# Conditioning products in column groups, key conversions of branch B moved into branch A

**Trace summary.** One profiled execution on the slowest core, in us unless ns is written; L12 is line 12 of the kernel. 1 busy time (PEld: TensorE's weight loads), 2 busy tenths in 40 slices (PEclk: granted clock), 3 DMA queues, 4 the chain that ended last, 5 costly groups with the idle time before them and its releaser, 6 DMA issues.

```text
span 1848.3 us, 30124 instructions
## 1 busy us (share of the span) xinstructions
PE 1777.5 (96%) x11062; PEld 1688.2 (91%) x11062; DVE 944.8 (51%) x2290; ACT 645.1 (35%) x1253; POOL 588.8 (32%) x335
## 2 busy tenths in 40 slices
PE   7899999999989998999999999999999999999996
PEld 2688999999979887779999999999999999999996
DVE  1657888899156765555655532323333232323234
ACT  4445566641255555453312240304040303121212
POOL 1421222224776651112322222323222333223330
PEclk9899999999999998999999999999999999999998
DMA  9230224242442235653341111111111111111102
GB/s 337 86 69 25 65 93 110 89 132 82 127 124 73 72 77 145 169 150 121 123 167 56 35 46 46 46 46 36 43 45 45 45 39 40 45 45 45 45 34 97
DMA packets 179321, 153.47 MB, mean 83 GB/s; under 512 B 20240, under 2 KB 162016, under 8 KB 178688
## 3 DMA queue, kind: packets, MB, share of 16 engines
q1 hardware_dynamic: 165968, 132.85, 24.8%
q10 hardware_dynamic: 13280, 19.64, 2.9%
HBM read 127.34 MB, written 25.19 MB: 83 GB/s over the span
## 4 chain that ended last, share of the span: by engine, by line
PE 82%; DVE 5%; DMA 4%; ACT 3%; SPq 2%; POOL 2%; issue 1%; DVEq 0%; POOLq 0%; ACTq 0%
PE psum L889 66%; PE psum L1195 3%; PE psum L1222 2%; PE psum L1186 2%; PE psum L1085 2%; PE psum L1045 2%; PE psum L984 1%; DMA q_raw<-zT_scratch 1%; POOL q_hl L805 1%; DMA ada_w<-in_w_ada 1%; DMA w_raw<-in_w_out 1%; DMA ada_c<-in_w_ada 1%; DVE u_lo L2123 1%; PE psum L930 1%; PE psum L1164 1%
## 5 line engine op out<-in xcount | busy, mean ns | idle before, releaser
L889 PE MATMUL psum<-h_hi,w_hi 128*128 128x362 f32 (+2 forms) x1392 | 458.2, 329 | 2.5 <-DVE h_lo L2101 1.6
L889 PE MATMUL psum<-h_lo,w_hi 128*128 128x362 f32 (+2 forms) x1392 | 457.9, 329 | 0.0
L889 PE MATMUL psum<-h_hi,w_lo 128*128 128x362 f32 (+2 forms) x1392 | 457.4, 329 | 0.0
L761 POOL CAST w_hi<-w_raw 128x1024 fp32r<-128x1024 f32 x112 | 125.7, 1123 | 1009.4 <-PEq L893 863.4
L763 POOL TENSOR_TENSOR w_lo<-w_raw,w_hi 128x1024 fp32r<-128x1024 f32 x112 | 281.5, 2514 | 9.0
L2085 DVE SCALAR_TENSOR_TENSOR xT<-psum,modT,xT 128x364 f32<-128x364 f32 (+3 forms) x288 | 136.2, 497 | 267.1 <-PE psum L889 267.1
L889 PEld LDWEIGHTS psum<-h_hi,w_hi 128*128 128x128 f32 x1392 | 261.7, 188 | 3.2 <-DVE h_lo L2101 1.9
L889 PEld LDWEIGHTS psum<-h_lo,w_hi 128*128 128x128 f32 x1392 | 262.0, 188 | 0.0
L889 PEld LDWEIGHTS psum<-h_hi,w_lo 128*128 128x128 f32 x1392 | 261.9, 188 | 0.0
L1647 ACT ACTIVATE u_relu<-u_relu,b_up 128x364 f32<-128x364 f32 (+3 forms) x128 | 63.4, 519 | 553.4 <-DVE u_relu L2135 553.4
L889 PE MATMUL psum<-u_hi,w_hi 128*128 128x362 f32 (+1 forms) x768 | 253.4, 330 | 3.2 <-DVE u_lo L2123 3.2
(11 more groups left out here) (295 smaller groups left out, 2967.6 us busy)
## 6 DMA issues: line engine op xcount, KB each, us to landing
w_raw<-in_w_in SPq DMA_DIRECT2D x32, 512.0 KB, 4.1
ada_c<-in_w_ada SPq DMA_DIRECT2D x32, 512.0 KB, 4.2
w_raw<-in_w_up SPq DMA_DIRECT2D x32, 512.0 KB, 4.1
w_raw<-in_w_down SPq DMA_DIRECT2D x32, 512.0 KB, 3.4
zT_scratch<-z_out ACTq DMA_DIRECT2D x27, 544.0 KB, 2.7
q_raw<-zT_scratch SPq DMA_DIRECT2D x32, 272.0 KB, 5.2
gate<-zT_scratch SPq DMA_DIRECT2D x16, 544.0 KB, 4.5
ada_w<-in_w_ada SPq DMA_DIRECT2D x4, 2048.0 KB, 12.8
```

Source lines behind the costliest of these rows:

```text
L761: pl.tensor_copy(w_hi[slot][:, :], w_raw[slot][:, :]).then_inc(sem("w_hi_made"), 1)
L889: ins = pe.matmul(bank(b, n), w[:, k, wc], x[:, a, c0:c0 + n], start=(m == 0 and p == 0), stop=(m == len(wk) - 1 and p == 2))
```

**Timings so far.**

| | before |
|---|---|
| time, median of 3 runs | 1854.78 us (1854.12 to 1858.07) |
| profiled execution: its time, its span | 1850.08 us, 1848.3 us |
| TensorE busy over the span | 1777.5 us, 96% |
| VectorE, ScalarE, GpSimd busy | 944.8, 645.1, 588.8 us |
| 747 to 843 us (branch B): TensorE, VectorE, ScalarE busy | 93.35, 54.89, 49.91 of 96.00 us |
| 705.6 to 716 us (start of B): TensorE busy, granted clock | 8.82 of 10.40 us, 0.53 |
| products of the conditioning chunks (line 1222) | 512 passes, 711.6 to 837.0 us, median 273 ns |

**Task.**

```python
mod = jnp.einsum('bd,de->be', jax.nn.silu(c), w_ada) + b_ada          # (1024) x (1024, 6144)
sh1, sc1, gt1, sh2, sc2, gt2 = jnp.split(mod[:, None, :], 6, axis=-1)
h = rms_norm(x, g_norm1) * (1.0 + sc1) + sh1
...
m = jnp.maximum(jnp.max(logits, axis=-1, keepdims=True), sink)         # branch B
p = jnp.exp(logits - m)
denom = jnp.sum(p, axis=-1, keepdims=True) + jnp.exp(sink - m)
p = (p / denom).astype(v.dtype)
return jnp.einsum('bngrts,bnsgd->bntgrd', p, v)
...
x = x + gt1 * jnp.einsum('btd,de->bte', merged, w_out)
h2 = rms_norm(x, g_norm2) * (1.0 + sc2) + sh2
```

**Patch.** The chunk's eight products are written to four groups of 32 output partitions, two products in each, with `silu(c)` padded to 32 columns; VectorE copies all 128 partitions out of PSUM, and one unit later a product with a matrix that picks rows 0, 32, 64, 96 (and 1, 33, 65, 97) adds the four sums and transposes them. The rows are no longer gathered and transposed after the last unit. In B the exponentials run two units ahead instead of three. The window keys are transposed, and the keys of B split, in the last four units of A, the window keys through the bank of the value products.

```diff
--- before.py
+++ after.py
@@ -293,7 +293,9 @@
         kBS_lo = at("kBS_lo", [P, 2, P], F32R, C + 4608)
         biasB = at("biasB", [P, 8, 2 * P], F32, C + SEL_W)
         ada_c = [at(f"ada_c{s}", [P, KT, P], F32, B + (2304, 12992)[s]) for s in range(2)]
-        ada_rows = at("ada_rows", [P, 8, P], F32, B + 14016)
+        silu_pad = at("silu_pad", [P, KT, 32], F32, z_out_at)
+        row_pick = at("row_pick", [P, 2], F32, z_out_at + 256)
+        ada_part = [at(f"ada_part{s}", [P, P], F32, z_out_at + 264 + P * s) for s in range(2)]
         biasBS = at("biasBS", [P, 4, 3 * CHUNK], F32, B)
         vwin = at("vwin", [P, P], F32, C + SEL_W + 2048)
         kwin_d = at("kwin_d", [P, 2, 2, HD], F32, W + 5568)
@@ -358,7 +360,7 @@
 
         def exp_ahead(n):
 
-            k = n + (2 if n < NA else 3)
+            k = n + 2
             return units[k] if k < (NA if n < NA else NU) else None
 
         def turned_after(n):
@@ -398,6 +400,8 @@
 
             return piece - (1 if u["br"] == "a" else 3)
 
+
+        KEYS_B = NA - 4
 
         mix_free = [max(g // 2 + 1 for g, _, _ in units[NU - 1]["groups"] + units[NU - 2]["groups"] + units[NU - 3]["groups"]
                         if g % 2 == s) for s in range(2)]
@@ -482,9 +486,9 @@
         IDX_TILES = [T_QI + 1, T_QI + 2, T_QI + 3, T_KV]
         NADA = 4 * DM // P
 
-        def ada_out_at(j):
-
-            return bank(6 + (NA + j) % 2, 512, slice(0, 2))[:, 2 * P:3 * P]
+        def ada_out_at(j, rows=slice(0, P)):
+
+            return bank(6 + (NA + j) % 2, 512, rows)[:, 2 * P:3 * P]
 
         def q_spans(g, odd):
 
@@ -1218,10 +1222,20 @@
             def ada_chunk(j):
 
                 pe.wait_ge(sem(f"ada_c_in{j % 2}"), 16 * (j // 2 + 1))
+                if j == 0:
+                    pe.wait_ge(sem("silu_padded"), 1)
+                if j >= 2:
+                    pe.wait_ge(sem("ada_copied"), j - 1)
                 for k in range(KT):
-                    ins = pe.matmul(ada_out_at(j), siluT[:, k::KT], ada_c[j % 2][:, k, :],
-                                    start=(k == 0), stop=(k == KT - 1))
+                    ins = pe.matmul(ada_out_at(j, slice(32 * (k % 4), 32 * (k % 4) + 32)), silu_pad[:, k, :],
+                                    ada_c[j % 2][:, k, :], start=(k < 4), stop=(k >= 4))
                 ins.then_inc(sem("ada_used"), 1)
+
+            def turn_ada(j):
+
+                pe.wait_ge(sem("ada_copied"), j + 1)
+                pe.matmul(bank(6 + (NA + j + 1) % 2)[:, 3 * P + 2 * j:3 * P + 2 * j + 2], ada_part[j % 2][:, :], row_pick[:, :],
+                          start=True, stop=True).then_inc(sem("ada_turned"), 1)
 
             def weigh_all(u):
 
@@ -1233,6 +1247,8 @@
                         pe.wait_ge(sem("y_turn_read"), 3 * pair + part + 1)
                 if u["n"] < 4:
                     pe.wait_ge(sem("kAS_lo_done"), u["n"] + 1)
+                if u["n"] == KEYS_B:
+                    pe.wait_ge(sem("kB_lo_done"), 1)
                 for k, (g, before, tiles) in enumerate(groups):
                     weigh(u, g, before, tiles)
                     if k + 2 < len(groups):
@@ -1254,9 +1270,12 @@
             logits(units[2])
             for u in units:
                 n = u["n"]
-                if 0 <= n - 1 - NA < NADA:
+                if 0 <= n - 1 - NA <= NADA:
                     pe.wait_ge(sem("y_done"), n - 2)
-                    ada_chunk(n - 1 - NA)
+                    if n - 1 - NA:
+                        turn_ada(n - 2 - NA)
+                    if n - 1 - NA < NADA:
+                        ada_chunk(n - 1 - NA)
                 pe.wait_ge(sem("probs_made"), n + 1)
                 for g, _, tiles in u["groups"][:2]:
                     turn_probs(u, g, tiles)
@@ -1264,6 +1283,13 @@
                     logits(ahead(n))
                 if n < 4:
                     turn_cacheA(n)
+                if n == KEYS_B:
+                    pe.wait_ge(sem("y_done"), n - 1)
+                    pe.wait_ge(sem("kwin_in"), 32)
+                    for g in range(2):
+                        ins = pe.transpose(bank(6 + n % 2)[:, (g + 1) * P:(g + 2) * P],
+                                           kwin_d[:, g, :, :].rearrange("p a d -> p (a d)"), ident[:, :])
+                    ins.then_inc(sem("kwin_turned"), 1)
                 for pair, part in turned_after(n):
                     if pair < 3:
                         turn_outputs_a(n, pair, part)
@@ -1274,11 +1300,6 @@
                         turn_outputs(pair, part)
                 if n + 1 == NA:
 
-                    pe.wait_ge(sem("kwin_in"), 32)
-                    pe.wait_ge(sem("piece_biased"), through(NA))
-                    for g in range(2):
-                        ins = pe.transpose(bank(0)[:, g * P:g * P + P], kwin_d[:, g, :, :].rearrange("p a d -> p (a d)"), ident[:, :])
-                    ins.then_inc(sem("kwin_turned"), 1)
                     pe.wait_ge(sem("kB_lo_done"), 2)
                     pe.wait_ge(sem("vwin_in"), 16)
                     logits(units[n + 1])
@@ -1287,9 +1308,6 @@
             weigh_all(units[NU - 1])
             for part in range(3):
                 turn_outputs(7, part)
-            for m in range(8):
-                ins = pe.transpose(bank(6, 1024)[:, m * P:m * P + P], ada_rows[:, m, :], ident[:, :])
-            ins.then_inc(sem("ada_turned"), 1)
 
 
             for g, _ in units[NU - 1]["turn"]:
@@ -1589,6 +1607,13 @@
                     probs(exp_ahead(n))
                 if n < 4:
                     keys_hi(kAS_hi[:, 512 * n:512 * n + 512], bank(6 + n % 2), "cacheA_turned", n + 1, "kAS_hi_done")
+                if n == KEYS_B:
+                    ac.wait_ge(sem("bias_masked"), len(masked_pieces))
+                    ac.wait_ge(sem("biasS_masked"), 8)
+                    keys_hi(kBS_hi[:, :, :].rearrange("p g k -> p (g k)"), bank(6 + n % 2, 3 * P)[:, P:3 * P],
+                            "kwin_turned", 1, "kB_hi_done")
+                if n == KEYS_B + 1:
+                    keys_hi(kB_hi[:, :, :], kB_raw[:, :, :], "kB_in", 32, "kB_hi_done")
                 for g, before, tiles in u["groups"][2:]:
                     copy_turned(g, before, P * len(tiles))
                 for pair in range(7):
@@ -1601,12 +1626,8 @@
                     else:
                         turn_hi(pair, part)
                 if n + 1 == NA:
-                    ac.wait_ge(sem("kB_in"), 32)
-                    keys_hi(kB_hi[:, :, :], kB_raw[:, :, :], "piece_made", through(NA), "kB_hi_done")
-                    keys_hi(kBS_hi[:, :, :].rearrange("p g k -> p (g k)"), bank(0, 2 * P), "kwin_turned", 1, "kB_hi_done")
                     probs(units[n + 1])
                     probs(units[n + 2])
-                    probs(units[n + 3])
             for part in range(3):
                 turn_hi(7, part)
 
@@ -1988,7 +2009,9 @@
                 dv.wait_ge(sem(f"probT_used{g % 2}"), before + 1)
                 j = n - NA
                 if 0 <= j < NADA:
-                    dv.tensor_copy(ada_rows[32 * (j % 4):32 * (j % 4) + 2, j // 4, :], ada_out_at(j))
+                    if j >= 2:
+                        dv.wait_ge(sem("ada_turned"), j - 1)
+                    dv.tensor_copy(ada_part[j % 2][:, :], ada_out_at(j)).then_inc(sem("ada_copied"), 1)
                 if u["blk"] is None:
                     for half in range(2):
                         r = slice(64 * half, 64 * half + 64)
@@ -2018,6 +2041,11 @@
                 if n < 4:
                     c = slice(512 * n, 512 * n + 512)
                     keys_lo(kAS_lo[:, c], bank(6 + n % 2), kAS_hi[:, c], "kAS_hi_done", n + 1, "kAS_lo_done")
+                if n == KEYS_B:
+                    keys_lo(kBS_lo[:, :, :].rearrange("p g k -> p (g k)"), bank(6 + n % 2, 3 * P)[:, P:3 * P],
+                            kBS_hi[:, :, :].rearrange("p g k -> p (g k)"), "kB_hi_done", 1, "kB_lo_done")
+                if n == KEYS_B + 2:
+                    keys_lo(kB_lo[:, :, :], kB_raw[:, :, :], kB_hi[:, :, :], "kB_hi_done", 2, "kB_lo_done")
                 for g, before, tiles in u["groups"][2:]:
                     copy_turned(g, before, P * len(tiles))
                 for pair, part in turned_after(n):
@@ -2029,10 +2057,14 @@
                     if pair >= 3:
                         turn_lo(pair, part)
                 if n + 1 == NA:
-                    keys_lo(kB_lo[:, :, :], kB_raw[:, :, :], kB_hi[:, :, :], "kB_hi_done", 1, "kB_lo_done")
-                    keys_lo(kBS_lo[:, :, :].rearrange("p g k -> p (g k)"), bank(0, 2 * P),
-                            kBS_hi[:, :, :].rearrange("p g k -> p (g k)"), "kB_hi_done", 2, "kB_lo_done")
-                    link(dv.memset(ada_rows[:, :, :], 0.0))
+                    link(dv.memset(silu_pad[:, :, :], 0.0))
+                    for s in range(2):
+                        ins = dv.tensor_copy(silu_pad[:, :, s:s + 1], siluT[:, KT * s:KT * s + KT].unsqueeze(2))
+                    link(ins)
```

(13 more changed lines are left out.)

**After the run.** Change in run time: +0.97%.

| | before | changed |
|---|---|---|
| time, median of 10 runs | 1854.66 us (1846.62 to 1858.07) | 1872.44 us (1861.06 to 1877.73) |
| ratio, 95% interval | | 1.0097 (1.0078 to 1.0117) |
| profiled execution: its time, span, mean granted clock | 1850.08 us, 1848.3 us, 0.987 | 1873.22 us, 1871.4 us, 0.963 |
| stretch of the 32 conditioning chunks | 711.6 to 837.0 us | 719.5 to 863.1 us |

The changed kernel is slower by about 18 us, and the stretch of the chunks is longer by 18.2 us. Rows of the view by stretches show where it went, first for the kernel before, then for the changed one. After the bounds come the length, the busy times of five engines (with counts), TensorE's granted clock, the share of DMA and its GB/s.

A forecast was written before the change was run, and what follows sets the result against it. The prediction took TensorE's nearly gapless chain of waits in B as the bound. Gains of 9 us (units), 2 us (handover), about 1 us (final transposes) and 2 us (exponentials) made 14 us: 1840 us, range 1826 to 1857.

The forecast's parts named there:

- The eight products of a chunk overlap in four column groups: TensorE, conditioning chunks in B: 16 passes side by side would take 0.8 us instead of 1.84 us.
- The turning product costs 0.15 us: TensorE in each unit of B: one new product turning the copied chunk adds about 0.15 us, priced by the transposes.
- TensorE waits about 0.5 us for the copy: Each unit of B: VectorE copies the chunk only after its logits, leaving TensorE idle about 0.5 us.
- allowance for the changes of head pairs: B, where the path goes through ScalarE's query conversion: a third off the 13 us gain, leaving 9 us.
- the period becomes 3.3 us instead of 3.71: A unit of B on TensorE: 1.87 + 0.8 + 0.15 + 0.5 us, saving 13 us over 32 units.
- The step from A to B gains 2 us: Handover: the 3.52 us wait for key conversions goes, the last units of A are delayed somewhat; net 2 us.
- the exponentials two units ahead 2 us: B: exponentials two units ahead instead of three let ScalarE copy sooner, a gain of 2 us.
- The 1 us for the eight final transposes: After the last unit: the eight final transposes are dropped, a gain of about 1 us.
- the groups run one after another: Rival in B: no overlap, period 4.36 us, 32 units lose 21 us, near 1872 us; chance of slower 0.13.

**Why the prediction was wrong.**

The main cause of the measured outcome: the new product that turns a chunk stands on TensorE right where VectorE's copy of that chunk is not yet done. It waited 30 times, 23.0 us in all, and with these gaps TensorE's granted clock was 0.72 of full over the 143.6 us of the chunks, where it had been 0.98 over 125.4 us. The change took some 31 us of work (at full clock, estimated as busy time times granted clock) from TensorE in this stretch, and paid for it with 17.9 us more idle time and 31.5 us more lost to the low clock. With the product moved one unit later, and a third buffer for the copies that this needs, the kernel took 1840.13 us, ratio 0.994 (0.9913 to 0.9967) to the kernel before, against 1.0097 as it stood.

Point by point, as the prediction put it:

- *The eight products of a chunk overlap in four column groups; 0.8 us instead of 1.84.* Right in the mechanism, and better in size: 0.57 us at full clock, 3.2 times as fast. The Trainium skill (TensorEngine Tiling, Theoretical Speedup) gives up to 4 times for a dimension of 32 or less; the trace stays under that.
- *The turning product costs 0.15 us.* It took 0.35 us at full clock: the price was taken from a transpose, which is one pass in the records, and this product is two.
- *TensorE waits about 0.5 us for the copy.* Right where the prediction looked: mostly 0.53 to 0.97 us at full clock, but 0.77 us on average over the 30 waits at either clock (23.0/30), and 1.66 to 2.57 us three times, where the next queries are made. The prediction's allowance for the changes of head pairs was for ScalarE; the trace shows VectorE: while GpSimd worked on the queries (2.49 us), one of its small instructions took 1.5 to 2.4 us instead of about 0.15, and the copy came behind it.
- *So the period becomes 3.3 us instead of 3.71, 13 us less over 32 units.* At full clock this held: mostly 3.26 to 3.49 us in the trace, away from the changes of head pairs. **This is the step that failed**: every term was taken at the full clock of the kernel before, while the same sentence put a gap into each of 32 units of an engine that had had hardly any. At half clock a unit took 5.6 to 6.0 us. In the trace the clock was 1.00 up to a gap of 2.57 us that ended at 742.06, behind gaps of 0.95 and 0.66 us, and the products behind it ran at half clock; the other two falls came right behind gaps of 1.67 and 1.66 us. The opposite test agrees: with products of no use put into the gap, the clock over the stretch was 0.91 and the kernel took 1856.67 us, ratio 1.0026 (1.0 to 1.0052), though TensorE did more. The Trainium skill (TensorE: Matmul & The Clock Gate, A second HAM failure mode: psum-queue depth-cycling) tells of a kernel whose short idle times between groups of products made the clock go back and forth between its two levels; this trace shows the same, with three falls in 143.6 us.
- *The step from A to B gains 2 us, the exponentials two units ahead 2 us.* Not found: with these parts and without the column groups the kernel took 1851.85 us, ratio 1.001 (0.999 to 1.0031). The 3.52 us of waiting for the keys did go, but the first chunk comes no sooner, since its load is issued only after the last result of A: from the last value products of A to the first chunk it was 10.35 us before and 10.11 us after. And the conversions delayed the end of A by 1.6 us: from the last bias mask of A to its last value products it was 20.3 us in each of the four kernels with the conversions moved, and 18.7 us in the two without. TensorE waited 1.20 us there for a copy that ScalarE made only after its 2.00 us for the keys. The 1 us for the eight final transposes was not measured by itself.
- *If it ends slower, then because the groups run one after another, near 1872 us.* The time came out so (1872.44 us), but by luck: the groups overlapped.

One thing in the profiled execution is not the change: the last bias mask of A was made 6.6 us later than in that of before (689.12 against 682.56 us), and most of this came in with a stretch of low clock (0.80 and 0.68 in the two tens from 640 to 660 us, 1.00 before the change), which by busy time cost about 4.7 us. The code there was not touched, and the kernel with the gap filled, the same up to there, shows 1.00. The kernel with the product one unit later has such a stretch too (0.59 from 600 to 612 us), so its gain does not come from there.

**What to carry to other kernels.**

Work that is taken from TensorE where it is the bound does not come back as time by itself: look what it will wait for next, and ask whether the gaps leave it at full clock, because a unit that is shorter at full clock (3.49 against 3.71 us here) can be longer at half (5.6 us). A result that goes through another engine and back, here product, copy, product, is better taken back one unit after its copy: here that and one more buffer of 128 x 128 turned a loss of 1% into a gain of 0.6%. Before moving a conversion ahead of a handover, find the last thing that the handover waits for; here it was a load, not the conversion.

**What was not expected of the hardware.**

More products made the changed kernel faster: 250 more passes in the stretch's records (1314 against 1064), none of them of use, shortened it from 143.6 to 127.7 us. They added more work than they took idle time away, so the gain is the clock's: 0.91 instead of 0.72.

The low clock outlasts what it came with. In the changed kernel its three falls stood at the three longest waits (2.57, 1.67, 1.66 us), and from 752 to 766 us waits of 0.53 to 0.97 us left it at 1.00; but behind the second fall it stayed at 0.50 for some 30 us (769 to 800), where no wait for the copy was longer than 0.95 us. Nor is a wait of over 1 us always there: with the column groups alone the clock also fell near 791 and 829 us, where the waits since it had risen were 0.53, 0.66 and 0.97 us. What decides between the two is not shown.

A VectorE instruction of 128x1 took 2.41 us instead of 0.16 while GpSimd made a part of the queries, and ended with it; six of GpSimd's instructions of this kind stand in the stretch, and each has one such beside it.

With the waits for the copy gone the clock was still only 0.85, so the gain of 0.6% is not all that the column groups have to give; what would hold the clock at full was not tried.
